# Where twenty-one cache copies stand in a hybrid decoder step

### What is the reference?

```python
def layer(h, p, win_caches, ret_state, ...):
    u = rms_norm(h, g_pre)
    z = jnp.einsum('bsd,de->bse', u, w_in)
    qa, ka, va, za, qr, kr, vr, zr, ga, gb = jnp.split(z, split_points, axis=-1)
    for g in range(N_GROUPS):
        ...
            buf = win_caches[g]
            full = jnp.concatenate([buf, jnp.stack([k_g, v_g], axis=2).astype(buf.dtype)], axis=1)
            o, l = dilated_gather(q_g, full[:, :, 0], full[:, :, 1], past, DILATIONS[g], WINDOWS[g], slopes[g])
            new_win.append(full[:, S:])
    ya = combine_groups(outs, lses).reshape(B, S, A_WIDTH) * jax.nn.silu(za)
    yr, r_new = retention_chunkwise(qr, kr, vr, ret_state, retention_log_decay())
    ...
    merged = jax.nn.sigmoid(ga) * (ya @ w_a_out) + jax.nn.sigmoid(gb) * (yr @ w_r_out)
    h = h + rms_norm(merged @ w_o, g_post)
    h = h + jax.nn.sigmoid(h @ w_ple_gate) * (p @ w_ple_proj)
    return h, new_win, r_new
```

### What does the change do?

The copies of the first pair are gone, each later pair issues three instead of four, and seven are issued in GpSimd's last loop, between its first and its second quarter of the output, behind a wait for the last gate block. The two row loads move from GpSimd's start to the middle of the second pair, without their wait for weight slot 3, and VectorE uses them in the third pair instead of the first.

```diff
@@ VectorE, in the loop over the pairs
-            if p == 0:
+            if p == 2:
                 dve.wait_ge(s_x2, 32)
                 dve.scalar_tensor_tensor(out=u_s, in0=u_s, scalar=rs_s, in1=g_bc[:], op0=ALU.mult, op1=ALU.mult)
                 dve.drain().then_inc(s_us, 1)
@@ GpSimd
-        pool.wait_ge(s_sqread, KD // 2)
-        pool.wait_ge(s_w[3], 16)
-        pool.dma_start(u_s, x_o[OWN:NC].broadcast_to([P, D])).then_inc(s_x2, 16)
-        pool.dma_start(g_bc[:], g_row.broadcast_to([P, D])).then_inc(s_x2, 16)
...
         for p in range(PAIRS):
-            copy_rows(1)
-            pool.wait_ge(s_kev, 2 * p + 1)
-            copy_rows(1)
+            if p:
+                copy_rows(1)
+                pool.wait_ge(s_kev, 2 * p + 1)
+                copy_rows(1)
             pool.wait_ge(s_kev, 2 * p + 2)
             pool.wait_ge(s_owna, p + 1)
             for n, src in ((0, k_t[:, :, A2:T + 1]), (2, k_t[:, :, K1 + OWN:K1 + NG1 + 1]), (4, k2_t)):
                 pool.dma_start(both(p, n), src).then_inc(s_kst, 16)
-            copy_rows(1)
+            if p == 1:
+                pool.wait_ge(s_sqread, KD // 2)
+                pool.dma_start(u_s, x_o[OWN:NC].broadcast_to([P, D])).then_inc(s_x2, 16)
+                pool.dma_start(g_bc[:], g_row.broadcast_to([P, D])).then_inc(s_x2, 16)
+            if p > 3:
+                copy_rows(1)
             pool.wait_ge(s_vev, 2 * p + 1)
             pool.wait_ge(s_vev, 2 * p + 2)
             pool.wait_ge(s_vzt, p + 1)
             for n, src in ((1, v_t[:, :, A2:T + 1]), (3, v_t[:, :, K1 + OWN:K1 + NG1 + 1]), (5, v2_t)):
                 pool.dma_start(both(p, n), src).then_inc(s_vst, 16)
-            copy_rows(1)
+            if p:
+                copy_rows(1)
...
         for i in range(4):
             c = slice(i * CG, (i + 1) * CG)
+            if i == 1:
+                pool.wait_ge(*loaded(("gate", 15)))
+                copy_rows(7)
+                assert copied[0] == len(moves)
             pool.wait_ge(s_pg, i + 1)
             pool.tensor_tensor(out_n[0:NC, c], out_n[0:NC, c], Y[0:NC, c], ALU.add).then_inc(s_out, 1)
             pool.wait_ge(s_out, i + 1)
             pool.dma_start(y_out[:, c], out_n[0:NC, c]).then_inc(s_yst, 16)
```

More of the change, by code:

```diff
@@ L1631, in _ @@
             copy_rows(1)
-        assert copied[0] == len(moves)
         pool.wait_ge(s_pu, KD)
```

### What does the profiler show before the change?

One profiled execution on the slowest core, in us unless ns is written; L12 is line 12 of the kernel. 1 busy time (PEld: TensorE's weight loads), 2 busy tenths in 40 slices (PEclk: granted clock), 3 DMA queues, 4 the chain that ended last, 5 costly groups with the idle time before them and its releaser, 6 DMA issues.

```text
span 1084.4 us, 15394 instructions; the slowest of 8 cores (1065.5 to 1084.4 us)
## 1 busy us (share of the span) xinstructions
PE 976.3 (90%) x5302; PEld 644.5 (59%) x5302; DVE 666.2 (61%) x970; ACT 301.3 (28%) x530; POOL 66.5 (6%) x95
## 2 busy tenths in 40 slices
PE   3689989999899989989948689998999999889886
PEld 1367778878777877866625345453445555545443
DVE  4857376364455365636864873777623556989796
ACT  3412021111101021111313010003214325778675
POOL 2200101011010101000000001000000000000011
PEclk9899989999899989999979898998999999999998
DMA  7999999999799999977479968999998899989980
GB/s 251 310 293 276 215 322 208 298 247 299 190 260 290 255 273 223 271 239 253 156 237 350 350 236 248 303 369 264 279 300 301 302 298 311 339 307 320 348 318 10
DMA packets 40955, 295.98 MB, mean 273 GB/s; under 512 B 5193, under 2 KB 5217, under 8 KB 8477
## 3 DMA queue, kind: packets, MB, share of 16 engines
q1 hardware_dynamic: 36384, 253.78, 73.9%
q0 software_dynamic: 4496, 41.22, 14.9%
HBM read 290.49 MB, written 26.48 MB: 292 GB/s over the span
## 4 chain that ended last, share of the span: by engine, by line
PE 63%; DVE 13%; DMA 12%; issue 3%; ACT 3%; DVEq 3%; ACTq 2%; POOL 0%; SPq 0%; POOLq 0%
DMA weight_blocks<-w_main 11%; PE ps L427 7%; PE ps L440 7%; PE ps L383 7%; PE ps L384 6%; PE ps L606 5%; PE ps L699 4%; PE ps L711 4%; DVE weight_parts L1104 4%; PE ps L370 4%; PE ps L397 3%; PE ps L399 3%; ACT weight_parts L863 2%; PE ps L398 2%; DVE sample_products_wide L1129 2%
## 5 line engine op out<-in xcount | busy, mean ns | idle before, releaser
L1104 DVE TENSOR_TENSOR weight_parts<-weight_blocks,weight_parts 128x512 fp32r<-128x512 f32 x304 | 208.2, 712 | 216.7 <-ACT weight_parts L863 204.7
L863 ACT ACTIVATE weight_parts<-weight_blocks 128x512 fp32r<-128x512 f32 x304 | 183.2, 628 | 330.5 <-DMA weight_blocks<-w_main 199.7
L427 PE MATMUL ps<-weight_blocks,hen_ret_scores_then_proj 128*64 128x512 f32 (+1 forms) x640 | 130.8, 543 | 14.1 <-DVEq L1146 14.1
L384 PE MATMUL ps<-scaled_input_high,weight_parts 128*128 128x258 f32 x512 | 136.9, 288 | 0.0
L383 PE MATMUL ps<-scaled_input_high,weight_parts 128*128 128x256 f32 x512 | 136.2, 286 | 0.0
L1129 DVE SCALAR_TENSOR_TENSOR sample_products_wide<-weight_blocks,hen_ret_scores_then_proj,sample_products_wide 128x1024 f32<-128x1024 f32 x90 | 116.8, 1298 | 6.0 <-issue 2.1
L440 PE MATMUL ps<-weight_blocks,t_then_gate_products_odd 128*64 128x512 f32 x384 | 96.7, 633 | 5.3 <-ACT scaled_input L995 3.9
L383 PEld LDWEIGHTS ps<-scaled_input_high,weight_parts 128*128 128x128 f32 x512 | 99.5, 194 | 0.0
L384 PEld LDWEIGHTS ps<-scaled_input_high,weight_parts 128*128 128x128 f32 x512 | 99.2, 194 | 0.0
L383 PE MATMUL ps<-scaled_input_low,weight_parts 128*128 128x256 f32 x256 | 79.9, 312 | 3.3 <-DVE weight_parts L1104 3.3
L427 PEld LDWEIGHTS ps<-weight_blocks,hen_ret_scores_then_proj 128*64 128x64 f32 x640 | 43.4, 142 | 66.0 <-issue 53.0
(11 more groups left out here) (261 smaller groups left out, 1277.2 us busy)
## 6 DMA issues: line engine op xcount, KB each, us to landing
weight_blocks<-w_main SPq DMA_DIRECT2D x234, 1024.0 KB, 10.2
_then_absorbed_then_tail<-x_t SPq DMA_DIRECT2D x4, 1026.0 KB, 10.1
weight_blocks<-w_kvc SPq DMA_DIRECT2D x4, 1024.0 KB, 10.8
es_then_rows_then_states<-x_n POOLq DMA_DIRECT2D x4, 1024.0 KB, 13.3
es_then_rows_then_states<-cache POOLq DMA_DIRECT2D x3, 1024.0 KB, 10.1
new<-cache POOLq DMA_DIRECT2D x3, 1016.0 KB, 10.9
es_then_rows_then_states<-state POOLq DMA_DIRECT2D x1, 2048.0 KB, 10.2
rs_out<-es_then_rows_then_states POOLq DMA_DIRECT2D x4, 512.0 KB, 4.1
```

Of the source, the lines that this page charges most:

```text
L384: mm = pe.matmul(ps[:, bank + 1, 0:T - 254], w, u[:, k, 256:T + 2], start=first, stop=last)
L427: mm = pe.matmul(ps[s * OWN:(s + 1) * OWN, bank, 0:width], u_near[:, k, OWN:2 * OWN], w[:, kk, s * width:(s + 1) * width], start=(k == 0), ...
L863: act.activation(parts[:, 0, p % PARTS, :], slot(b)[:, (p % 4) * CG:(p % 4 + 1) * CG], ACT.Copy).then_inc(s_hi, 1)
L1104: dve.tensor_tensor(parts[:, 1, p % PARTS, :], slot(SPLIT[p // 4])[:, (p % 4) * CG:(p % 4 + 1) * CG], parts[:, 0, p % PARTS, :].bitcast(F3 ...
```

### How long did it take before?

| | |
|---|---|
| median of 3 runs (lowest, highest) | 1092.68 us (1090.83, 1162.46) |
| profiled execution, its own time | 1085.88 us |
| its span, slowest core (all cores) | 1084.4 us (1065.5 to 1084.4) |
| granted clock, by core | 0.953 to 0.965 |
| PE / DVE / ACT / POOL busy | 90% / 61% / 28% / 6% |
| DMA | 295.98 MB, mean 273 GB/s |
| HBM read, written | 290.49 MB, 26.48 MB |
| chain that ended last | PE 63%, DVE 13%, DMA 12%, issue 3%, ACT 3% |
| the 21 copies, first and last issue | 55.1 us, 788.7 us |
| the 21 copies, issue to landing | 7.6 / 14.6 / 33.7 us (least, median, most) |

### What was expected?

The prediction took the kernel from 60 us to the fourth pair's end to be bound by transfers; 20 us saved less 7 us of longer tail gave 13 us off 1092.7, forecast as 1080 us, range 1066 to 1096.

### Did it help?

Run time stayed within half a per cent, up by 0.44%.

Over 21 executions of each kernel on several chips the changed kernel took 1091.77 us (median; 1089.45 to 1183.79) and the kernel before 1087.1 us (1082.5 to 1162.46). The ratio is 1.0044, with a 95% interval from 1.0025 to 1.0064: 0.4% slower. The kernel before varies with the chip: 1090.8 and 1092.7 us beside its profile, 1069.9 to 1076.6 on the first chip used for the experiments.

The account below looks back on a forecast made before the run.

Parts of the forecast that it names:

- the pairs are bound by their transfers before the change: From 60 us to the fourth pair's end: transfers set the time, DMA engines busy 93 to 100% at 226 to 292 GB/s.
- 20 us are saved ahead of the tail: First to fourth pair: of 28 to 29 us less transfer time, 20 us are saved and carried to the end.
- 12 of them in the first pair: First pair: 24 us less transfer time, of which an estimated 12 us become a gain.
- nothing lost in the second: Second pair: row loads against one copy less add 4 us of transfers, covered by the surplus in the weight ring.
- 8 us in the last two: Third and fourth pair: one copy less in each saves 4 us apiece, 8 us in all.
- the cap: First pair: TensorE's own work limits the gain to an estimated 12 us of the 24.
- seven copies take 29 us and end the kernel 6 to 7 us after its former end: Tail: 7.3 MB at 255 GB/s take some 29 us, ending near 1088, 6 to 7 us later counted from the last weight.
- the 4.1 us taken from the mean: Price of one copy on all 16 engines, about 4.1 us, from the software queue's 3.9 us a MB.
- that last block near 1058 us: Tail: the last gate block, slice 32 of the last view, lands near 1058 us and the seven copies are issued then.
- The strongest rival: TensorE and VectorE hold the pairs, almost nothing is saved, copies stretch the tail 10 us: 1101 us; no separate chance given.

### Why was the prediction wrong?

**The main cause of the measured outcome** is that the seven copies at the end cost 19 to 20 us of time, more than the stages ahead of them gained. Left in, the kernel ended 25.7 us behind its last output store; with them left out 5.3 us. The cores reach this point almost together, 1034 to 1044 us after each one's start, and a copy both reads and writes the shared memory. While all eight copied, each moved 157 to 180 GB/s with its DMA engines at a busy share of 0.96 to 1.07, four of them 157 to 158, which is 6.6 us for a copy of 1.04 MB; the slowest copy landed 36.8 to 40.5 us after its issue. With seven loads in their place the kernel took 1072.0 us against 1066.4 without either (one execution each), and the last landed after 20.4 to 23.1 us; with the copies on the weights' hardware queue it still landed after 35.5 to 38.5 us, and with the seven other cores idle after 22.1 us.

The Trainium skill, HBM Reference, Specifications (TRN2), states that the two cores of a pair share the bandwidth of one memory, about 358 GB/s for each when both stream. If reading and writing both count against that share, which is taken as given here, the 157 to 180 GB/s of a core stand for 314 to 360 GB/s (an estimate), and the trace agrees.

That it is the neighbour that counts, more than the other six cores, can be read from the packets of the copies. In the changed kernel core 7 began its seven 10.3 us before its neighbour, core 6. Its first three cost 3.1, 4.3 and 3.1 us of all engines and its last four 6.0 to 6.3; on core 6 the first four cost 6.0 to 6.6 us and the last three, when core 7 must have been through, 4.0, 3.1 and 3.2, although cores 1, 2 and 4 were still copying. Cores 0 and 1, 2 and 3, and 4 and 5 show the same with two cheap copies and offsets of 4 to 5 us. When the changed kernel ran once more, core 7 began only 1.1 us ahead, and one copy on each of the two stayed near 3 us (3.1 and 3.5). The cheap price is that of a core running alone, 2.9 to 3.3 us. This reading takes the cores' starts as simultaneous, and no run had just one of two neighbours idle, so it is strong but not shown by an experiment.

**That the pairs are bound by their transfers before the change** was right for the profiled kernel: 45.3% of the chain on core 2 and 27.7% on core 0 was waiting for weight blocks, and none of it after. It differs by core, with 6.2% on core 1, and it was less so on the first chip of the experiments, where the kernel before took 1069.9 to 1076.6 us and the gain ahead of the tail was 5 to 6.5 us.

**That 20 us are saved ahead of the tail**, 12 of them in the first pair, nothing lost in the second and 8 us in the last two: measured 4, 0 and 9 us, 13 together, as a mean over the cores at the end of the fourth pair. The term that was mis-sized is the first pair's. The prediction said TensorE's work would cap it, and put the cap too far off: with the change each pair takes 94.5 us on every core whatever the transfers do, and with the nine copies of the pairs left out beside the last seven the kernel is no faster (1067.9 against 1066.4 us). The second and the last two pairs came out as reckoned.

**That seven copies take 29 us and end the kernel 6 to 7 us after its former end, counted from the last weight block**, is the step that turned the sign. The 29 us came from the software queue's mean of 3.9 us a MB. That row mixes copies with loads, and loads cost half (310 to 324 GB/s against 158). By their own packets the copies of the kernel before already cost 4.8 us each on core 0 (4.6 to 5.3 by core) and not the 4.1 us taken from the mean; at the end, with both neighbours copying, they cost 6.0 to 7.1. The slowest copy of core 2 took 39.6 us to land, and from the last weight block's landing to the end it is 47 us (1043.1 to 1090.4, core 2) where it was 28 (1056.4 to 1084.4, core 0): 19 us later instead of 6 to 7. The prediction had put that last block near 1058 us, 1.6 us too late. With 13 us saved and 19 to 20 lost the profiled span had to grow by 6 to 7 us; it grew by 6.0, and the medians by 4.7 us.

**The strongest rival** was a tail 10 us longer over pairs that gain nothing, which would have given 1101 us. The pairs gained; the tail was twice as costly as even that.

### What carries over to other kernels?

Work moved into the idle end of a kernel is free only up to the length of that end, and it runs there at a price of its own: here about 22 us lay between the last weight block and the last output store, room for an estimated three copies at 6.6 us, and seven were put there. Where neighbouring cores copy at the same time, price a copy from memory to memory as two transfers (here 6.0 to 7.1 us, against 2.9 to 3.3 on a core alone), and read the price from the copies' own records in such a stretch, not from a queue's mean over loads and copies. And before taking transfers out of a stage, find the floor of the next engine: once TensorE had its 94.5 us a pair, nine further copies less bought nothing.

### What did the runs show of the hardware that was not expected?

With eight cores copying, one core's engines move 157 to 180 GB/s at a share of 0.96 to 1.07; loads on the same software queue reach 310 to 324 GB/s on two neighbouring cores, and one core alone, copying, 317 GB/s. The choice of queue changed the slowest landing by core only from 36.8 to 40.5 us to 35.5 to 38.5 us. At the end of the kernel a copy's price followed the neighbouring core: about 3 us of all engines while the neighbour didn't copy, 6.0 to 7.1 while it did.

In the tail of core 2 TensorE's clock was granted at 0.54 of full speed, near its lower level of 1.2 GHz, from 1051.0 to 1054.5 us, after TensorE had waited 0.92 us before 1048.5 and 1.69 us before 1051.1 for VectorE's splits; matmuls there follow each other every 0.43 us in the chain, and every 0.23 us once the clock is full again. Windows and chain of the changed kernel, core 2 (the DMA shares of so short windows swing far above and below 1, which is why rates are read over 20 us here):

```profile
1051.00:1054.50 3.50, 3.42 (x9) 1.92 (x10) 2.43 (x4) 1.26 (x2) 0.48 (x1) 0.54 1.82 297
1055.00:1060.00 5.00, 5.00 (x23) 2.95 (x22) 4.38 (x7) 3.80 (x6) 0.00 (x0) 1.00 1.11 187
```

```profile
1053.71 0.43 PE ps L397
...
1055.14 0.23 PE ps L398
```
